# The second FFN product by Strassen's seven products in an encoder block

## What was changed

F2 becomes one level of Strassen's scheme: `hid` (tokens by features) and the weight are each cut into two by two quarters, seven products of 512 tokens by 2,048 features by 512 columns are formed, and VectorE adds each into one or two quarters of the result. M6 is accumulated in the PSUM banks of M3, and M7 in those of M1. The sums of `hid` quarters are formed on VectorE: one in the last part of F1, the others in F2, into `xs` (the space of the wide weight `bigW`, whose load for stage 1 now comes after M2) or in place. The weight operands: two are quarters of the weight, read as before; the other five are differences and sums, formed once on each core in stage 0 from 16 parts of 512 KB, by VectorE in three buffers during A, Y and F1, written to a scratch tensor in DRAM as bf16 and read from it on the SyncE queue in both stages. Each product is worked token tile by token tile. The affine pass of LN1's result moves from F2 into F1. In stage 1 three tiles are normalized with ScalarE and GpSimd instead of VectorE alone.

```diff
+F2_ORDER = ("M5", "M3", "M2", "M6", "M4", "M1", "M7")
+
+F2_PLAIN = {"M2": 0, "M5": 1}
+F2_PLACE = {"M3": 0, "M4": 1, "M1": 2, "M6": 3, "M7": 4}
...
-        p["F2"][h] = [add("w_ff2", q * 4, 4, ((h * 512, 512),)) for q in range(8)]
+    p["F2"] = [[add("w2q" if m in F2_PLAIN else "scratch", q * 4, 4, ((0, 512),)) for q in range(4)] for m in F2_ORDER]
...
+F2_BANK = {"M5": 0, "M3": 4, "M2": 0, "M6": 4, "M4": 0, "M1": 4, "M7": 4}
+
+F2_INTO = {
+    "M5": ((0, 1, 1, True), (0, 0, -1, True)),
+    "M3": ((0, 1, 1, False),),
+    "M2": ((1, 0, 1, True), (1, 1, -1, True)),
+    "M6": ((1, 1, 1, False),),
+    "M4": ((1, 0, 1, False), (0, 0, 1, False)),
+    "M1": ((1, 1, 1, False),),
+    "M7": ((0, 0, 1, False),),
+}
+N_INTO = 4 * sum(len(v) for v in F2_INTO.values())
...
+PRE_A = {5: 0, 7: 1, 9: 2, 11: 3}
+PRE_Y = {1: 4, 2: 5, 3: 6, 4: 7, 5: 8, 6: 9}
+PRE_F = {9: 10, 17: 11, 25: 12, 33: 13, 41: 14, 49: 15}
+N_EARLY = 10
+
+def pre_buffer(k):
+
+    if k % 2:
+        return 1, k // 2
+    return (0, k // 2) if k < N_EARLY else (2, (k - N_EARLY) // 2)
+
+AFF_AT = {12 + 3 * tt: tt for tt in range(8)}
...
+END_DVE = (5, 7, 1, 2, 3)
+END_POOL = (4, 6, 0)
+END_ACT = (4, 5, 6, 7, 1, 0, 2, 3)
...
+                        left = {"M5": xs, "M3": hid[:, 0:16, 0:512], "M2": xs, "M6": hid[:, 0:16, 512:1024],
+                                "M4": hid[:, 16:32, 512:1024], "M1": hid[:, 0:16, 0:512], "M7": hid[:, 16:32, 0:512]}[m]
+                        onto = m in ("M6", "M7")
+
+                        def operands_ready(q):
+                            slot_ready(st, W_PLAN["F2"][g][q])
+                            if m in ("M5", "M2", "M6"):
+                                e.wait_ge(d_x, st * 20 + {"M5": 0, "M2": 4, "M6": 8}[m] + q + 1)
+                            elif q == 0 and m == "M3":
+                                e.wait_ge(d_hid, st * 64 + 64)
+                            elif q == 0 and m in ("M1", "M7"):
+                                e.wait_ge(d_x, st * 20 + {"M7": 16, "M1": 20}[m])
+
+                        def bank_ready(t):
+                            if m in ("M5", "M3"):
+                                e.wait_ge(a_relu, st * 64 + 56 + F2_BANK[m] + t + 1)
+                            else:
+                                e.wait_ge(d_f2, into_done(st, {"M2": "M5", "M6": "M3", "M4": "M2", "M1": "M6", "M7": "M1"}[m], t))
+
+                        def product(q, t, k, bank, c=0, n=512):
+                            W = block(st, W_PLAN["F2"][g][q])
+                            return e.matmul(ps[:, bank, 0:n], lhsT=left[:, 4 * q + k, t * 128:(t + 1) * 128], rhs=W[:, k, c:c + n],
+                                            start=q == 0 and k == 0 and not onto, stop=q == 3 and k == 3, skip_group_check=onto)
+
+                        if m in F2_BY_CHUNK:
+                            for q in range(4):
+                                operands_ready(q)
+                                for t in range(4):
+                                    if q == 0:
+                                        bank_ready(t)
+                                    for k in range(4):
+                                        i = product(q, t, k, F2_BANK[m] + t)
+                                    if q == 3:
+                                        i.then_inc(pe_f2, 1)
+                                if q < 3:
+                                    i.then_inc(pe_fq, 1)
+                            continue
+                        for t in range(4):
+                            bank_ready(t)
+                            split = st == ST - 1 and m in ("M1", "M7") and t == 3
+                            if split and m == "M1":
+                                e.wait_ge(d_f2, into_done(st, "M4", 3))
+                            for c, n, bank in ((0, 256, 3), (256, 256, 7)) if split else ((0, 512, F2_BANK[m] + t),):
+                                for q in range(4):
+                                    if t == 0:
+                                        operands_ready(q)
+                                    for k in range(4):
+                                        i = product(q, t, k, bank, c, n)
+                                    if t == 3 and q < 3 and (c or not split):
+                                        i.then_inc(pe_fq, 1)
+                                if m == "M7" or not split or c:
...
+                def form_operands(k):
+                    at, earlier = pre_buffer(k)
+                    b, c = raw[at], summed[at]
+                    e.wait_ge(l_raw[at], 16 * earlier + 16)
+                    e.tensor_tensor(out=c[:, 0, :], in0=b[:, 0, :], in1=b[:, 1, :], op=ALU.add).then_inc(d_pre, 1)
+                    e.tensor_tensor(out=c[:, 1:3, :], in0=b[:, 0:2, :], in1=b[:, 2:4, :], op=ALU.add).then_inc(d_pre, 1)
+                    e.wait_ge(d_pre, 4 * k + 2)
+                    e.tensor_tensor(out=b[:, 2, :], in0=b[:, 2, :], in1=b[:, 1, :], op=ALU.subtract).then_inc(d_pre, 1)
+                    e.tensor_tensor(out=b[:, 3, :], in0=b[:, 3, :], in1=b[:, 0, :], op=ALU.subtract).then_inc(d_pre, 1)
...
+                        if half == 0 and fc in (19, 23, 27, 31):
+                            k = fc - 19
+                            e.wait_ge(d_hid, n + 1)
+                            e.wait_ge(pe_o, st * 8 + 8)
+                            e.tensor_tensor(out=xs[:, k:k + 4, :], in0=hid[:, k:k + 4, 0:512], in1=hid[:, 16 + k:20 + k, 0:512], op=ALU.add).then_inc(d_x, 1)
...
+                    def into(m, t, c=0, w=512, more=0):
+                        e.wait_ge(pe_f2, m_no(st, m, t) + 1 + (more if m == "M7" else 0))
+                        for j, (rows, col, sign, first) in enumerate(F2_INTO[m]):
+                            tt = 4 * rows + t
+                            cs = slice(col * 512 + c, col * 512 + c + w)
+                            if first:
+                                e.wait_ge(d_aff, st * 8 + tt + 1)
+                            elif j == 0:
+                                e.wait_ge(d_f2, into_done(st, m, 0) - len(F2_INTO[m]))
+                            r = rq[tt][:, cs]
+                            p = ps[:, 3 if w == 256 and c == 0 else F2_BANK[m] + t, 0:w]
+                            e.scalar_tensor_tensor(out=r, in0=r, scalar=ALPHA if first else 1.0, in1=p,
+                                                   op0=ALU.mult, op1=ALU.add if sign > 0 else ALU.subtract).then_inc(d_f2, 1)
+                        return into_done(st, m, t) + more
+
+                    def stats(tt, col, done, c=0, w=512, o=0):
+                        e.wait_ge(d_f2, done)
+                        e.bn_stats(out=st2[tt][:, o:o + 6], in_=rq[tt][:, col * 512 + c:col * 512 + c + w]).then_inc(d_st2, 1)
+
+                    for t in range(4):
+                        into("M5", t)
+                    e.wait_ge(d_hid, st * 64 + 64)
+                    for k in (0, 4, 8, 12):
+                        e.tensor_tensor(out=xs[:, k:k + 4, :], in0=hid[:, k:k + 4, 512:1024], in1=hid[:, 16 + k:20 + k, 512:1024], op=ALU.add).then_inc(d_x, 1)
+                    e.wait_ge(d_x, st * 20 + 8)
+                    for k in (0, 4, 8, 12):
+                        e.tensor_tensor(out=hid[:, k:k + 4, 512:1024], in0=hid[:, k:k + 4, 512:1024], in1=hid[:, k:k + 4, 0:512], op=ALU.subtract).then_inc(d_x, 1)
+                    for t in range(4):
+                        stats(t, 1, into("M3", t), o=6)
+                    for k in (0, 4, 8, 12):
+                        e.tensor_tensor(out=hid[:, 16 + k:20 + k, 0:512], in0=hid[:, 16 + k:20 + k, 0:512], in1=hid[:, 16 + k:20 + k, 512:1024], op=ALU.subtract).then_inc(d_x, 1)
+                    for t in range(4):
+                        into("M2", t)
+                    for k in (0, 4, 8, 12):
+                        e.tensor_tensor(out=hid[:, k:k + 4, 0:512], in0=hid[:, k:k + 4, 0:512], in1=hid[:, 16 + k:20 + k, 512:1024], op=ALU.add).then_inc(d_x, 1)
+                    for t in range(4):
+                        into("M6", t)
+                    for t in range(4):
+                        stats(4 + t, 0, into("M4", t) - 1)
+
+                    def aggregate(tt, n, o=12):
+                        e.wait_ge(d_st2, st * 16 + n)
+                        e.bn_aggr(out=st2[tt][:, 18:20], in_=st2[tt][:, 0:o]).then_inc(d_agg, 1)
+                        if not ending or tt in END_POOL:
+                            e.wait_ge(d_agg, agg_no(st, tt) + 1)
+                            e.tensor_scalar(out=st2[tt][:, 20:21], in0=st2[tt][:, 19:20], scalar1=LN_EPS, scalar2=None, op0=ALU.add).then_inc(d_eps, 1)
+
+                    for t in range(4):
+                        if ending and t == 3:
+                            into("M1", 3, 0, 256)
+                            stats(7, 1, into("M1", 3, 256, 256), o=6)
+                        else:
+                            stats(4 + t, 1, into("M1", t), o=6)
+                        aggregate(4 + t, 9 + t)
```

(112 more changed lines are left out.)

206 lines of the change are left out of this document (110 added, 96 removed).

## What the kernel has to compute

```python
# D_MODEL 1024, D_FF 4096, ALPHA = 2 ** 0.25
p = jnp.einsum('bsd,dn->bsn', x, w_in[l])            # B_A, C_A, H_A, U_B, V_B, gates
...
a = b_a * _centred_depthwise_conv(c_a * h_a, conv_w[l])
bb = _spatial_gate(jax.nn.gelu(u_b), jax.nn.gelu(v_b), v_norm_g[l], v_norm_b[l], w_s[l], b_s[l])
y_a = jnp.einsum('bsc,cd->bsd', a, w_pa[l])
y_b = jnp.einsum('bsc,cd->bsd', bb, w_pb[l])
mix = jnp.einsum('bsd,de->bse', g_a * y_a + g_b * y_b, w_o[l])
x = _layernorm(ALPHA * x + mix, ln1_g[l], ln1_b[l])
hid = jnp.square(jax.nn.relu(jnp.einsum('bsd,df->bsf', x, w_ff1[l])))
ffn = jnp.einsum('bsf,fd->bsd', hid, w_ff2[l])
x = _layernorm(ALPHA * x + ffn, ln2_g[l], ln2_b[l])
```

## Where the time went without the edit

| | |
|---|---|
| time, median of 3 runs | 1138.55 us (1138.4 to 1138.59) |
| the profiled execution's own time | 1138.16 us |
| its span, slowest core | 1136.6 us |
| TensorE matmuls busy (PE) | 1123.2 us, 99% |
| TensorE weight loads (PEld), beside the matmuls | 546.2 us |
| VectorE (DVE) | 527.1 us, 46% |
| ScalarE (ACT) | 267.7 us, 24% |
| GpSimd (POOL) | 156.1 us, 14% |
| granted TensorE clock, mean of each core | 0.998 to 0.999 |
| DMA | 114.86 MB, mean 101 GB/s |
| chain of waits that ended last | PE 96%, DMA 2%, others about 1% or less each |

### Profiler output for the unedited kernel

How to read it: one execution, slowest core, us unless ns; L and a number is a source line. 1 busy time by engine, 2 the same in 40 slices (tenths; PEclk the granted TensorE clock), 3 DMA queues, 4 the chain that set the end, 5 groups by cost and what they waited for, 6 DMA issues and landing times.

```text
span 1136.6 us, 15741 instructions; the slowest of 8 cores (1135.1 to 1136.6 us)
## 1 busy us (share of the span) xinstructions
PE 1123.2 (99%) x5696; PEld 546.2 (48%) x5696; DVE 527.1 (46%) x760; ACT 267.7 (24%) x442; POOL 156.1 (14%) x264
## 2 busy tenths in 40 slices
PE   8999999999999999999999999999999999999997
PEld 3455555444444444444455555554444444444444
DVE  2854556222258343421566545642222864442356
ACT  2223422211124333000022342221111333330000
POOL 4511200000023000200120120000000311000000
PEclk9999999999999999999999999999999999999999
DMA  9994874344676564854367439465443728444412
GB/s 152 148 184 112 160 147 107 57 72 71 93 112 108 95 114 75 123 101 74 75 132 147 97 93 192 75 103 83 72 69 52 115 38 130 77 79 81 80 57 93
DMA packets 49084, 114.86 MB, mean 101 GB/s; under 512 B 20720, under 2 KB 22256, under 8 KB 48496
## 3 DMA queue, kind: packets, MB, share of 16 engines
q0 software_dynamic: 25488, 88.09, 47.9%
q1 hardware_dynamic: 23520, 25.75, 8.0%
HBM read 189.33 MB, written 8.39 MB: 174 GB/s over the span
## 4 chain that ended last, share of the span: by engine, by line
PE 96%; DMA 2%; POOL 1%; DVE 1%; issue 1%; ACT 0%; DVEq 0%; ACTq 0%; POOLq 0%
PE ps L306 64%; PE ps L596 19%; PE ps L570 5%; PE ps L480 5%; DMA ring<-wfirst 2%; PE ps L412 1%; PE ps L320 1%; PE ps L506 1%; POOL ring L1025 0%; POOL regR L1029 0%; PE ps L487 0%; DVE t L791 0%; DVE regQ L855 0%; DVE regP L799 0%; ACT t L641 0%
## 5 line engine op out<-in xcount | busy, mean ns | idle before, releaser
L306 PE MATMUL ps<-regR,ring 128*128 128x512 bf16 (+1 forms) x3072 | 609.3, 357 | 0.2 <-DVE t L874 0.2
L306 PEld LDWEIGHTS ps<-regR,ring 128*128 128x128 bf16 x3072 | 298.1, 98 | 292.5 <-issue 1.2
L596 PE MATMUL ps<-ring,regP 128*128 128x512 bf16 (+1 forms) x1056 | 221.4, 373 | 0.0
L1038 POOL DMA_DIRECT2D ring<-wblk x144 | 77.1, 541 | 704.7 <-PE ps L306 568.8
L596 PEld LDWEIGHTS ps<-ring,regP 128*128 128x128 bf16 x1056 | 103.3, 98 | 118.0
L306 PE MATMUL ps<-regP,ring 128*128 128x512 bf16 x640 | 144.0, 379 | 0.0
L962 DVE TENSOR_TENSOR regP<-t 128x512 bf16<-128x512 f32 x128 | 87.8, 692 | 118.2 <-ACT t L773 118.2
L922 DVE TENSOR_TENSOR t<-ps,t 128x512 f32<-128x512 f32 x64 | 44.1, 692 | 180.6 <-ACT t L755 180.6
L773 ACT ACTIVATE t<-ps 128x512 f32<-128x512 f32 x128 | 76.2, 597 | 138.3 <-PE ps L306 135.2
L306 PEld LDWEIGHTS ps<-regP,ring 128*128 128x128 bf16 x640 | 62.5, 98 | 75.8 <-issue 0.7
L755 ACT ACTIVATE t<-ps,colv 128x512 f32<-128x512 f32 x64 | 43.9, 689 | 189.8 <-PE ps L306 189.8
(11 more groups left out here) (77 smaller groups left out, 585.0 us busy)
## 6 DMA issues: line engine op xcount, KB each, us to landing
ring<-wblk POOLq DMA_DIRECT2D x128, 512.0 KB, 7.5
bigW<-wbig POOLq DMA_DIRECT2D x4, 2048.0 KB, 21.2
regQ<-x SPq DMA_DIRECT2D x16, 512.0 KB, 5.6
y<-regQ SPq DMA_DIRECT2D x15, 512.0 KB, 2.6
ring<-wblk POOLq DMA_DIRECT2D x16, 384.0 KB, 9.1
regR<-xT POOLq DMA_DIRECT2D x16, 256.0 KB, 13.1
ring<-wfirst POOLq DMA_DIRECT2D x10, 128.0 KB, 13.4
t<-ln1g SPq DMA_DIRECT2D x2, 512.0 KB, 23.0
```

Source lines behind the costliest of these rows:

```text
L306: i = e.matmul(ps[:, bank, o:o + n], lhsT=l, rhs=r, start=k == 0, stop=k == len(pairs) - 1)
L596: i = e.matmul(ps[:, bank, 0:n], lhsT=hid[:, fc, tt * 128:(tt + 1) * 128], rhs=W[:, k, c0:c0 + n], start=fc == 0, stop=fc == 31)
L1038: e.dma_start(out=ring[:, i % NS, 0:nk * ncol], in_=wb_d[b * 128:(b + 1) * 128, 0:nk * ncol]).then_inc(l_slot[i % NS], 16)
```

## Forecast, written ahead of the run

TensorE was taken as the bound, busy 1123.2 of 1136.6 us. 1138.55 - 27.3 (fewer matmuls) + 3.8 (stage boundary) + 3.4 (tail) + 1.3 (small waits) = 1119.8 us, range 1114 to 1129.

## On the chip

Run time stayed within half a per cent, up by 0.47%.

The kernel with the change took 1143.63 us (median of 19 runs) against 1138.55 us. The ratio of its runs to those of the kernel before is 1.0047, 95% interval 1.0037 to 1.0058: slower by half a per cent, where 1119.8 us was forecast. Medians here are over all runs of a kernel, ratios leave out the few runs in which one die was disturbed, and where the two differ the text says so.

What follows compares the result with a forecast made beforehand.

Steps and rivals of the forecast that it cites:

- 128 fewer matmuls are worth 27.3 us: Second FFN product, both stages: 448 matmuls instead of 512 at 0.2135 us each, 95.6 instead of 109.3 us per stage.
- Small waits for transfers cost 1.3 us together: Allowance of 1.3 us for operand sums in the mixer stage and M3's first blocks queued behind the LN2 vectors.
- The strongest way to slower: four blocks freed late, wanted 16 us later, do not land in time: Weight loads in F2: without overlap, some 14 us lost at each of a few products, about 1150 us; unlikely, slower 0.05.
- Sums of weights and of hidden rows fit under the matmuls: VectorE, busy 40.0 of 109.3 us in the first stage's product, has room; each sum is ready before its product starts.
- 3.8 us at the boundary between the stages: After stage 0's M7, VectorE ends 7.7 us late; the next mixer's third group waits for a bank, 3.8 us against 0.2.
- 3.4 us more at the end: Tail after the last matmul: two norms in M7 leave VectorE 2.3 us behind, and a half tile adds 1.1 us.

## Review

### Why the prediction was wrong

The main cause of the measured outcome: in the first of the two stages the scheme gained next to nothing, because the eight 256 KB loads of the next stage's activations filled the DMA engines just when weight blocks were wanted. They had been issued 11 us ahead of the third product's blocks in the same queue, and on five of the eight cores TensorE waited 9.0 to 11.4 us for these; on the other three it waited 5 to 7 us for the second product's blocks, which came through another queue beside them. With these loads issued behind the blocks, and nothing else changed, the kernel took 1132.0 us instead of 1143.6, and 0.9940 of the kernel before. The second cause is the end: GpSimd's full-width operations held up VectorE's, and with them on 8 of 1,024 columns the kernel took 1137.9 us (6.8 us less by the ratios), and the stretch behind the last matmul 11.1 instead of 17.7 us. With both removed (and the loads of LN2's two vectors moved as well) the kernel took 1127.5 us, still some 8 us above the forecast; what the profile shows of this are waits on most cores, 1.4 to 3.1 us for VectorE's last sum of hidden rows and 2.2 to 2.8 us for ScalarE just ahead of it, and the slower clock behind them.

Point by point:

- *128 fewer matmuls are worth 27.3 us.* Right, and slightly low. The stretch used for it (109.3 us) was a little shorter than the stage's product, whose 512 matmuls took 110.5 us, 0.216 each. Seven products took 96.9 us in the second stage: 13.8 us each stage, 27.6 in all.
- *Small waits for transfers cost 1.3 us together.* This is the step that failed. In the first stage the transfers cost 16.8 us on the slowest core: 10.9 us of waits and 5.9 us more, mostly from the slower clock behind them. The estimate set four blocks of 512 KB against the best rate of the page of before, as if they had the DMA engines for themselves. It left out what stood ahead in the same queue and beside it in the other one. The code shows both: in GpSimd's queue the loads of the next stage's activations stand ahead of the third product's blocks, and SyncE's queue loads the second product's blocks at the same time. In the second stage, where no such loads are, the same four blocks landed in 11.9 us and on seven of the eight cores the products followed each other without a gap.
- *The strongest way to slower: four blocks freed late, wanted 16 us later, do not land in time.* Right in kind, and wrongly held unlikely. It was put down to landings that do not overlap and priced at 14 us for each of a few products. It happened once, for about the price of one. Late freeing alone did no harm here: with the other loads out of the way the blocks landed in 8.2 us, and no core waited over 0.4 us for them.
- *Sums of weights and of hidden rows fit under the matmuls.* Right in VectorE's busy time, wrong in its order: three cores waited 1.8 to 2.2 us in the first product. With the first cause removed, six of the eight cores still waited 1.3 to 3.1 us in the first product, since VectorE had stood up to 11 us for the last part of the weight. When that part was put 8 of the 64 groups of the first FFN product earlier, this wait vanished, but transposing transfers came late instead, and TensorE waited 4 to 8 us at the start of the first FFN product. The kernel took 1136.7 us instead of 1132.0.
- *3.8 us at the boundary between the stages.* Right: VectorE, behind with four norms, gave back the bank 3.2 us late, and the stages up to the next product took 3.0 us longer on the slowest core and two others. On the other five they took 4.2 to 4.8 us longer, since the clock fell behind this wait too.
- *3.4 us more at the end.* VectorE's backlog was sized rightly, as the run with GpSimd's operations narrowed shows: 11.1 us against 7.6 before on most cores, 3.5 more. What was left out is that GpSimd works on its own tiles at the same time, and that four of VectorE's 1.28 us operations became 2.7 to 3.4 us beside it: 6.6 us more.

The sum by measured terms on the slowest core: -27.6 + 16.8 + 3.0 + 9.7, and 3.4 us ahead of the first stage's product, which only this core had and which arose in its first 42 us, are the +5.3 us of the spans. With the activations' loads moved, and the whole computation done, the kernel took 1132.0 us, some 6.5 us less than before the change. So the scheme pays here; its first schedule does not.

The Trainium skill, "SBUF — State Buffer", section "Who interferes with whom", says that VectorE and GpSimd share one pair of SBUF ports, that a VectorE instruction with two SBUF inputs contends with a GpSimd instruction that reads SBUF, and that the shared pair is an exclusive lock, where the order of issue decides who blocks. The trace agrees: in all four pairs VectorE's operation ended 1.07 to 1.09 us after GpSimd's. In three of them GpSimd's had begun first; in the fourth the two begin within 0.01 us.

The Trainium skill, "TensorE: Matmul & The Clock Gate", section "HAM oscillation — how this bites in real kernels", says that waits for transfers can set the clock back, so that the work behind them starts slowly. The trace agrees: after waits of 6.28 and 2.49 us the granted clock was 0.50 (1.2 GHz) for a slice of 4 us without a gap, 0.87 in the next, then 1.00.

### What to carry to other kernels

When a change shortens a stage that hides transfers, list every transfer that is under way in that stretch, in the order of issue of each queue, and ask for each block what stands ahead of it; what nobody needs soon goes behind what is needed next. On a kernel that is 99% TensorE a late block can be paid twice, by its wait and by the slower clock behind it: 10.9 and 5.9 us here. And work given to GpSimd while VectorE has two-input operations on the critical path can cost more than it saves: ask what the two engines do at the same time.

### What the runs showed of the hardware

- A VectorE operation of 128x1024 f32 with two SBUF inputs takes 1.28 us alone. Beside a GpSimd operation of the same shape (2.3 to 3.2 us), it shows 2.74 to 3.43 us.
- The sum of two bf16 operands of 128x2048 in SBUF took 1.22 to 1.23 us, so 2,048 bf16 elements cost less than 1,024 f32 elements. The Trainium skill, "VectorE: DVE Perf Modes", section "The perf-mode tier table", gives 1224 ns for this shape of `tensor_tensor`; the trace agrees.
- The same four 512 KB loads took 8.2 us to land with nothing ahead in their queue, 11.9 us in the second stage, and 22.8 us behind 2 MB of other loads.
- A wait of TensorE of 3.2 us at the stage boundary was followed by a granted clock of 1.00 on three cores (4, 6 and 7) and by a slice of 4 us at 0.67 on core 0.
- With DMA work this dense the eight cores spread: 1134.1 to 1141.4 us in one execution, against 1135.1 to 1136.6 before. The waits come on different cores for different blocks (the scratch blocks of M3 on cores 0, 2 and 4, the blocks of M2 on the others), and the slowest core sets the time.
